# Modulation products on four groups of 32 partitions of TensorE

**Trace summary.** One profiled execution on the slowest core, in us unless ns is written; L12 is line 12 of the kernel. 1 busy time (PEld: TensorE's weight loads), 2 busy tenths in 40 slices (PEclk: granted clock), 3 DMA queues, 4 the chain that ended last, 5 costly groups with the idle time before them and its releaser, 6 DMA issues. The chain is left out here.

```text
span 2556.6 us, 25483 instructions
## 1 busy us (share of the span) xinstructions
PE 2336.6 (91%) x7678; PEld 1279.0 (50%) x7678; DVE 1741.7 (68%) x4266; ACT 1153.9 (45%) x3145; POOL 872.0 (34%) x802
## 2 busy tenths in 40 slices
PE   9999999999998999898989998899989988889776
PEld 5786555544553434454545444478755443334222
DVE  6866988877667666757676766564547666666665
ACT  2352567844445444535444534411424444444444
POOL 0001443443444434434443444100115434444442
PEclk9999999999999999999999999999999999999999
DMA  9434999999999999999999999595169999999997
GB/s 381 139 116 134 424 426 426 407 425 427 411 425 427 426 426 415 427 425 427 425 426 421 427 425 424 218 378 198 35 240 390 427 427 426 427 427 427 427 427 324
DMA packets 146682, 949.72 MB, mean 371 GB/s; under 512 B 16496, under 2 KB 22128, under 8 KB 44272
## 3 DMA queue, kind: packets, MB, share of 16 engines
q0 software_dynamic: 112608, 834.72, 78.0%
q1 hardware_dynamic: 33936, 113.37, 11.9%
HBM read 946.98 MB, written 1.05 MB: 371 GB/s over the span
## 5 line engine op out<-in xcount | busy, mean ns | idle before, releaser
L1138 PE MATMUL pY<-uv,diag 128*128 128x512 f32 x3072 | 1450.1, 609 | 180.8 <-ACT diag L1216 179.9
L1371 DVE SCALAR_TENSOR_TENSOR uv<-uv,H 128x1024 f32<-128x1024 f32 x768 | 940.1, 1225 | 558.1 <-DMA uv<-uv_dram,idx 557.0
L1020 POOL DMA_INDIRECT uv<-uv_dram,idx x768 | 850.1, 1107 | 1290.3 <-PE pY L1138 1090.9
L1138 PEld LDWEIGHTS pY<-uv,diag 128*128 128x128 f32 x3072 | 556.4, 191 | 946.7 <-issue 499.7
L1208 ACT ACTIVATE gelu<-dots 128x1 f32<-128x1 f32 x768 | 154.9, 202 | 891.1 <-DVE uv L1371 889.7
L1216 ACT ACTIVATE diag<-cst,coef 128x128 f32<-128x128 f32 x768 | 308.3, 401 | 72.6 <-ACT coef L1212 2.6
L1212 ACT ACTIVATE coef<-gelu,gate 128x1 f32<-128x1 f32 x768 | 226.3, 295 | 28.1 <-ACT gelu L1208 0.4
L1043 PE MATMUL pqs<-hT,wring 128*128 128x256 f32 x512 | 115.7, 380 | 0.7 <-ACT S L1191 0.7
L127 PE MATMUL plh<-hT,wring 128*128 128x256 f32 x512 | 112.4, 381 | 1.7 <-PEq L71 1.6
L1043 PEld LDWEIGHTS pqs<-hT,wring 128*128 128x128 f32 x512 | 97.4, 190 | 26.7 <-issue 15.2
L127 PEld LDWEIGHTS plh<-hT,wring 128*128 128x128 f32 x512 | 96.9, 190 | 15.7 <-issue 2.9
(11 more groups left out here) (449 smaller groups left out, 2154.7 us busy)
## 6 DMA issues: line engine op xcount, KB each, us to landing
wring<-peer_q_dram SPq DMA_DIRECT2D x36, 512.0 KB, 11.4
arena<-ada_w_dram POOLq DMA_DIRECT2D x8, 2048.0 KB, 10.4
wring<-w_in_dram SPq DMA_DIRECT2D x24, 512.0 KB, 3.7
aw<-ada_w_dram POOLq DMA_DIRECT2D x6, 2048.0 KB, 8.8
uv<-uv_dram,idx POOLq DMA_INDIRECT x768, 14.8
arena<-ada_w_dram SPq DMA_DIRECT2D x12, 1024.0 KB, 9.1
arena<-hg_zz_dram SPq DMA_DIRECT2D x16, 512.0 KB, 8.4
wring<-hg_zz_dram SPq DMA_DIRECT2D x16, 512.0 KB, 7.4
```

Source lines behind the costliest of these rows:

```text
L1020: nc.gpsimd.indirect_dma_start(out=uv[:, n % SLOTS, :], out_offset=None, in_=t[f"uv{l}"], in_offset=bass.IndirectOffsetOnAxis(ap=idx[:, s ...
L1138: last = nc.tensor.matmul(pY[:, b, half * 512:(half + 1) * 512], diag[:, n % DIAGS, :], uv[:, n % SLOTS, D + half * 512:D + (half + 1) * 512],
L1371: v.scalar_tensor_tensor(out=uv[:, j, 0:D], in0=uv[:, j, 0:D], scalar=1.0, in1=H2[:, own, :], op0=ALU.mult, op1=ALU.mult, accum_out=dots[: ...
```

**Timings so far.**

| what | us |
|---|---|
| median of 3 runs | 2562.3 (2559.3 to 2563.76) |
| the profiled execution: span | 2556.6 |
| PE busy | 2336.6 (91%) |
| DVE busy | 1741.7 (68%) |
| ACT busy | 1153.9 (45%) |
| POOL busy | 872.0 (34%) |
| DMA | 949.72 MB, mean 371 GB/s |

**Reference program.**

```python
sc, scc = silu(c), silu(c_ctx)
for l in range(2):
    mod  = split(sc  @ ada_w[l] + ada_b[l], 6)      # 1024 -> 6 x 1024
    modc = split(scc @ ada_w[l] + ada_b[l], 6)
    h  = rms_norm(x,  norm1_g[l]) * (1 + mod[1])  + mod[0]
    hc = rms_norm(xc, norm1_g[l]) * (1 + modc[1]) + modc[0]
    y, yc = mixer_l(h, hc)                          # attention + convolution, then HGRN
    x = x + mod[2] * y
    h2 = rms_norm(x, norm2_g[l]) * (1 + mod[4]) + mod[3]
    x = x + mod[5] * peer_ffn(h2)                   # top-k experts, rows gathered from memory
    ...                                             # the same for the context in layer 0
return rms_norm(x, final_norm_g)
```

**Patch.** A copy of the conditions, padded with zeros to 32 columns for each of the eight products (`quarter`), becomes the weights. Product k goes to partitions 32 (k mod 4) to 32 (k mod 4) + 31 of the bank, so each group of partitions holds the sum of two products. ScalarE copies all 128 partitions of the bank, and the turn multiplies with a selection matrix of two columns (ones where the partition modulo 32 is 0, or 1) in place of two columns of the identity, which adds the four partial sums. GpSimd clears `quarter` in place of `rows`.

```diff
-C_ID, C_MASK, C_IOTA, C_COS, C_SIN, C_END = 0, 128, 384, 400, 656, 912
+C_ID, C_MASK, C_IOTA, C_COS, C_SIN, C_SEL, C_END = 0, 128, 384, 400, 656, 912, 914
...
+        quarter = hT[:, 4, XX].rearrange("p (k n) -> p k n", k=KT)
...
-            g.memset(rows[:], 0.0).then_inc(s_zero, 1)
+            g.memset(quarter[:], 0.0).then_inc(s_zero, 1)
...
                 for k in ks:
-                    last = mm(to[0:2, :], scT[:, k, :], aw[slot[g]][:, k * 512:(k + 1) * 512],
-                              start=(k == 0), stop=(k == KT - 1))
+                    at = 32 * (k % 4)
+                    last = mm(to[at:at + 32, :], quarter[:, k, :], aw[slot[g]][:, k * 512:(k + 1) * 512],
+                              start=(k < 4), stop=(k >= 4), skip_group_check=True)
...
-                    last = mm(pc[:, 8 * g + 2 * q:8 * g + 2 * q + 2], rows[:, q * P:(q + 1) * P], ident[:, 0:2],
+                    last = mm(pc[:, 8 * g + 2 * q:8 * g + 2 * q + 2], rows[:, q * P:(q + 1) * P], cst[:, C_SEL:C_END],
                               start=True, stop=True)
...
-            pe.wait_ge(s_sc, 1)
+            pe.wait_ge(s_sc, 2)
...
                 act.wait_ge(m_tensor, i + 1)
-                if i == 0:
-                    act.wait_ge(s_zero, 2)
-                else:
+                if i >= 1:
                     act.wait_ge(m_rturned, i)
-                a.copy(rows[0:2, :], bank[0:2, :]).then_inc(m_rows, 1)
+                a.copy(rows[:], bank[:]).then_inc(m_rows, 1)
...
             a.activation(scT[:], scT[:], ACT.Silu).then_inc(s_sc, 1)
+            act.wait_ge(s_zero, 2)
+            act.wait_ge(s_sc, 1)
+            a.copy(quarter[:, :, 0:2], scT[:]).then_inc(s_sc, 1)
...
+    cst[:, C_SEL:C_END] = np.arange(P)[:, None] % 32 == np.arange(2)
```

**After the run.** The kernel needs nearly the same time, 0.3% less.

| | before | after |
|---|---|---|
| median, us (7 runs each) | 2562.85 (2559.3 to 2564.64) | 2555.49 (2550.93 to 2559.58) |
| the profiled execution: span, us | 2556.6 | 2554.5 |
| PE busy, us | 2336.6 | 2331.5 |
| mean granted TensorE clock | 0.990 | 0.984 |

The ratio is 0.997, with a 95% interval of 0.996 to 0.998: the change is worth 7.4 us, with an interval of about 5 to 10. The profiled execution of after took 2556.29 us by its own time. The two traced spans differ by 2.1 us only. That pair understates the change: 31 later executions of the kernel before had spans of 2557.3 to 2567.3 us, so the traced one, with 2556.6, was shorter than any of them. Its granted clock, 0.990, was also above all of theirs (0.983 to 0.989), while the traced execution of after, with 0.984, lies among the lower of its own seven (0.981 to 0.989).

What follows compares the result with a forecast made beforehand. TensorE's order and data arrival were taken to bound the front phase's head and foot. Head 3.5 plus foot 2.8, less about 0.8 for clock and copies, gave 5.5 us: 2556.8 us, range 2552.5 to 2562.0.

Steps and rivals of the forecast that it cites:

- clock and copies: Less about 0.8 us in the sum, as the mean for a lower TensorE clock and the wider and added copies.
- Two passes in flight: Modulation products: both passes of one product share a group, so about two overlap, not four; eight products take about 3.9 us.
- The foot, 2.8 us: Last modulation of the front phase: its two halves fall from 3.60 to about 2.2 us each, 2.8 us won.
- The head, 3.5 us: Start of the front phase: normalisation moves to about 20.3 us, first projection to about 37 from 40.65 us, 3.5 us won.
- The arrivals: Head: the next weights, the constants and x arrive and give part of the gain back, leaving 3.5 us.
- 1.5 us on a fall: Head: longer gaps on TensorE may lower its clock, costing about 1.5 of the 3.5 us.
- Later phases only shift: After the front phase: the gathers that fill most of the span come later and should only shift.
- The other side: Groups do not overlap, products stay at 7.03 us, copy and colder TensorE cost 1 to 2 us: 2564 us; slower 0.09.

**Why the prediction was right in its sum and wrong in two of its steps.**

The forecast was 5.5 us faster (2556.8 us), from 3.5 us at the head of the front phase (its first two modulations), 2.8 us at the foot (the third) and 0.8 us off for clock and copies. The measured time is 2555.49 us, 7.4 us faster with an interval of about 5 to 10 us. That the sum came so near is in part luck, as the terms show.

**The main cause is that products on different groups of 32 partitions run at the same time.** Eight products take 1.92 us where they took 7.03, 3.7 times less. With the same padded products all on one group they took 7.03 us, and the kernel took 2562.88 us against 2563.02 before; on four groups it took 2555.49. So neither the padding nor the new weights made the gain.

**Two passes in flight: wrong.** The prediction took 3.9 us for eight products, since both passes of one product share a group. The weight loads of the changed kernel show bursts (timeline of PEld: start us, us busy):

```profile
14.41 0.19 PEld L381 LDWEIGHTS f_a<-aw,hT 128*32 128x32 f32 x8 [3.04 <-issue]
14.88 0.15 PEld L381 LDWEIGHTS f_a<-aw,hT 128*32 128x32 f32 x4 [0.27 <-issue]
15.30 0.16 PEld L381 LDWEIGHTS f_a<-aw,hT 128*32 128x32 f32 x4 [0.27 <-issue]
```

After a first eight, four loads come every 0.42 to 0.47 us, which is the time of one pass before (7.03 us / 16). So four passes are in flight; in what order the passes of one product run is not shown. The Trainium skill, "TensorEngine Tiling (Array Packing)", section "Key Properties", says that different tiles can load weights and multiply in parallel; by the 1.92 us this trace agrees.

**The foot, 2.8 us: right in kind, too small.** The third modulation runs as two halves around the sums of the second norm, and both are on the path to the barrier. They were put at 2.2 us each and took 1.07 and 1.06. The stretch from the third modulation to the next phase's first projection fell from 19.94 to 16.56 us in the pair of traces, 3.4 us less, though in both the clock fell at the end (0.81 and 0.74 as the mean from 220 to 229 us). Between kernels in which the clock held there it fell from 18.29 us (all on one group) to 13.80 us (four groups, fillers at the head), 4.5 us less. With the foot alone changed, the kernel took 2559.93 us, 3.1 us less than before (interval 1.0 to 5.4).

**The head, 3.5 us: the step that failed.** The normalisation did move, from 25.02 to 21.55 us; 20.3 had been forecast, but the sums ahead of it take 3.69 us by themselves, from 17.82 us. The first projections were forecast for about 37 us and started at 40.60, against 40.65 before. Two terms were mis-sized. The arrivals take more: with filler products (on constants or zeros, only there to keep TensorE busy) in every gap the clock held at 1.00 and the projections started at 38.37 us, behind x, which landed at about 35.0 us, and its squares, which ended at 37.5. So 2.3 us of the 3.5 are left. And the clock took all of that in the trace. The prediction had put 1.5 us on a fall, a figure that it worked out from no row, and only 0.8 us, for the copies too, entered the sum. Faster products left TensorE idle for 3.59 us, until the constants landed; the granted clock then fell to 0.50, and the two fillers that stand ahead of the projections took 3.50 us where they took 1.96 before, about 2.2 us past the moment (38.4 us) at which the first modulated tile was ready. Which idle stretch brings the fall is not shown: with the 3.59 us filled and two more fillers ahead of the projections the clock still fell to 0.50 from 36 to 38 us. With the head alone changed, the kernel took 2560.85 us, 2.2 us less than before, and the interval of its ratio reaches 1.0.

**Later phases only shift: right in this pair of traces.** From the start of the next phase to the end it is 2327.2 us before and 2328.0 us after. Within the front phase the projections' start carried over: with every gap at the head filled, 2.28 us earlier there was 2.28 us earlier at the third modulation. In the eight traces the stretch between the two took 168.8 to 170.2 us.

**What the sum hides.** In the traces an error of 3.5 us at the head was covered by a foot that gave more, and in the timed gain by a part that the traces do not show. The traced front phase is 2.9 us shorter, and 4.5 us is what the foot gives at an even clock; the time fell by 7.4. Three things blur this. The last fillers ahead of the barrier took 6.66 us in the trace of after and 3.68 us in kernels with the clock held, so the foot's share differs between executions. From the next phase to the end the eight traces took 2327.2 to 2334.7 us, with the kernel before's the shortest of all. And a trace shows one execution: it says that the clock took the head's gain there, not how often it does. By the times the head may be worth more: with the foot alone changed the kernel took 2559.93 us, with head and foot 2555.49, 4.4 us less, though the two were not run together. A half clock at the head of the kernel before was tried as a further reason: with fillers between its first two turns, that kernel took 2563.12 us against 2562.66, so nothing of it shows. What share of the 7.4 us lies beyond the 2.9 to 4.5 us of the foot, and whether it comes from the head, stays open; the lower end of the interval, 5.1 us, is near 4.5.

**The other side.** Without overlap the prediction feared 2564 us; with all products on one group it was 2562.88 us, no slower than before.

**What to carry to other kernels.**

Where few columns of weights meet a long stream, spread the partial products over the groups of partitions and let a matrix product that is there anyway add the sums: here 7.03 us became 1.92, and the padding by itself cost nothing that shows (2562.88 against 2563.02 us). Then look at what TensorE does with the time it wins: here it idled for 3.59 us ahead of an arrival that did not move, its clock fell, and the work behind, fillers included, ran at half rate (3.50 us for 1.96). Fillers that fit a gap at full clock can become the wait at half clock, and filling only two of the gaps did not hold it; so read the granted clock of the stretch next to the busy share.

**What the runs showed of the hardware.**

- Both passes of a float32 product go to the same group, yet four passes were in flight: on four groups 16 passes took 1.92 us, against 7.03 us on one.
- Fillers in two of the gaps did not hold the clock (0.50 from 36 to 38 us); fillers in all of them did (1.00), with the projections 2.75 us earlier (38.37 against 41.12).
- With the same work for TensorE at the head, the clock was at 1.00 from 38 to 41 us in the trace of the kernel before and at 0.50 in that of the kernel with the foot alone changed. The first projections started at 40.65 and 43.90 us, the third modulation at 209.46 and 214.06 us: more apart than the 2.3 us that the change is worth at the head with the clock held.
